# Reordered loads, GLU groups and convolutions in the first projection stage of a hybrid attention and convolution layer

**Profile.** One profiled execution on the slowest core, in us unless ns is written; L12 is line 12 of the kernel. 1 busy time (PEld: TensorE's weight loads), 2 busy tenths in 40 slices (PEclk: granted clock), 3 DMA queues, 4 the chain that ended last, 5 costly groups with the idle time before them and its releaser, 6 DMA issues.

```text
span 1256.9 us, 21435 instructions; the slowest of 8 cores (1250.4 to 1256.9 us)
## 1 busy us (share of the span) xinstructions
PE 1169.6 (93%) x7900; PEld 646.7 (51%) x7900; DVE 577.9 (46%) x1270; ACT 377.5 (30%) x495; POOL 102.1 (8%) x196
## 2 busy tenths in 40 slices
PE   1878998899999999998999998999999999999996
PEld 1444554686444458765767544544444444444442
DVE  5654677414843322357554676633333333331443
ACT  3523444322011013555555555411111111111211
POOL 0110101010100110000000000110111011000000
PEclk9989999899999999999999999999999999999998
DMA  7858798245373363022020224353664586406633
GB/s 192 228 107 192 171 209 167 65 70 107 83 136 72 74 126 91 27 42 52 27 60 27 60 35 68 44 93 67 101 98 75 97 134 107 89 7 167 201 145 123
DMA packets 51365, 126.85 MB, mean 101 GB/s; under 512 B 5824, under 2 KB 12096, under 8 KB 48064
## 3 DMA queue, kind: packets, MB, share of 16 engines
q0 software_dynamic: 27648, 62.93, 31.8%
q1 hardware_dynamic: 23328, 62.44, 16.0%
q10 hardware_dynamic: 288, 0.11, 0.0%
HBM read 171.33 MB, written 17.04 MB: 150 GB/s over the span
## 4 chain that ended last, share of the span: by engine, by line
PE 82%; DVE 7%; DMA 4%; issue 3%; ACT 3%; SPq 0%; DVEq 0%; ACTq 0%
PE ps L1116 18%; PE ps L680 13%; PE ps L648 13%; PE ps L1165 9%; PE ps L516 5%; PE ps L797 5%; PE ps L1126 4%; PE ps L1120 4%; PE ps L768 3%; PE ps L885 3%; PE ps L562 2%; DMA r<-usc 2%; DVE zoz L841 1%; PE ps L477 1%; DMA r<-xo 1%
## 5 line engine op out<-in xcount | busy, mean ns | idle before, releaser
L1116 PE MATMUL ps<-hTo,wring 128*128 128x512 bf16 x1024 | 226.2, 379 | 0.0
L172 POOL DMA_DIRECT2D wring<-wp x176 | 93.4, 544 | 945.4 <-PE ps L768 305.8
L1116 PEld LDWEIGHTS ps<-hTo,wring 128*128 128x128 bf16 x1024 | 100.2, 98 | 120.6
L778 ACT ACTIVATE r<-ps 128x1024 bf16<-128x1024 f32 (+1 forms) x128 | 122.7, 967 | 89.8 <-PE ps L768 84.8
L516 PE MATMUL ps<-hTo,wring 128*128 128x384 bf16 x768 | 135.6, 339 | 13.6 <-ACT hTo L431 5.2
L1133 ACT ACTIVATE zoz<-zoz 128x512 f32<-128x512 f32 x64 | 40.2, 629 | 279.2 <-DVE zoz L1131 279.2
L648 PE MATMUL ps<-wring,hTo 128*128 128x256 bf16 x1024 | 120.4, 273 | 1.2 <-PE ps L768 1.2
L797 PE MATMUL ps<-r 128*128 128x129 bf16 x1216 | 101.5, 221 | 17.4 <-DVE small L821 7.8
L516 PEld LDWEIGHTS ps<-hTo,wring 128*128 128x128 bf16 x768 | 76.7, 101 | 71.3 <-issue 26.8
L680 PE MATMUL ps<-hTo,wring 128*128 128x512 bf16 x512 | 111.8, 379 | 0.0
L648 PEld LDWEIGHTS ps<-wring,hTo 128*128 128x128 bf16 x1024 | 96.5, 98 | 20.5 <-issue 9.7
(11 more groups left out here) (129 smaller groups left out, 1134.1 us busy)
## 6 DMA issues: line engine op xcount, KB each, us to landing
wring<-wp POOLq DMA_DIRECT2D x176, 256.0 KB, 7.1
r<-usc SPq DMA_DIRECT2D x32, 287.2 KB, 5.8
zoz<-xt SPq DMA_DIRECT2D x16, 512.0 KB, 6.5
hTx<-wop POOLq DMA_DIRECT2D x8, 1024.0 KB, 15.9
hTo<-xr SPq DMA_DIRECT2D x8, 1024.0 KB, 7.2
out<-hTo SPq DMA_DIRECT2D x16, 512.0 KB, 3.1
r<-xo SPq DMA_DIRECT2D x10, 768.0 KB, 8.7
ks<-r SPq DMA_DIRECT2D x32, 128.0 KB, 2.3
```

The source lines that it names most:

```text
L172: eng.dma_start(out=it[1][0], in_=it[1][1]).then_inc(self.dsem[it[2]], 16)
L778: t.op('act', lambda e: e.activation(out=et[:, :, 0:w], in_=src, func=AF.Exp, scale=0.125), reads=[('ps', pb), ('ps', pb + 1)], writes=[(' ...
L1116: t.op('pe', lambda e, dc=dc, k=k, w=w, o=o, cs=cs, tg=tg: e.matmul(o[k], lhsT=w[:, dc, cs], rhs=rhs512(dc, tg), start=(dc == 0), stop=(dc ...
```

**Timings so far.**

| | before |
|---|---|
| median of 3 runs | 1262.53 us (1262.22 to 1278.6) |
| profiled execution: its time / its span on the slowest core | 1258.71 us / 1256.9 us |
| spans of the eight cores | 1250.4 to 1256.9 us |
| granted TensorE clock of the cores | 0.984 to 0.986 |
| TensorE busy | 1169.6 us (93%) |
| VectorE / ScalarE / GpSimd busy | 577.9 / 377.5 / 102.1 us |
| chain that ended last | TensorE 82%, VectorE 7%, DMA 4%, issue 3%, ScalarE 3% |
| HBM read / written | 171.33 / 17.04 MB |

**Computes.**

```python
h = rms_norm(x, norm_pre_w, 1e-6)
q, k, v, z_a, u_glu, z_c, ga, gc = split(h @ w_in)       # 4 x 1024 | 2 x 1024 | 1024 | 2 x 2048
# branch A: differential attention, 8 heads, causal, partial rotary
o = diff_attention(rotary(q), rotary(k), v, lam)
o = rms_norm(o, subln_w, 1e-5) * (1 - lam_init) * silu(z_a)
y_attn = o @ w_o_attn
# branch B: Conformer convolution
u = u_glu + b_glu
u = u[..., :1024] * sigmoid(u[..., 1024:])               # GLU
u = causal_depthwise_conv(u, w_dw, width=31) + b_dw
u = silu(layer_norm(u)) * silu(z_c)
y_conv = u @ w_pw2 + b_pw2
m = sigmoid(ga) * y_attn + sigmoid(gc) * y_conv
out = x + rms_norm(m @ w_out, norm_post_w)
```

**Change tried.** The third weight panel is asked for together with the second, ahead of x chunks 8 to 11, and the waits that order these transfers are on earlier chunks. glu_mm(0, 0) is emitted ahead of the first factor spread; glu_mm(2, 0) and (2, 1) ahead of the groups with g = 2. The convolutions come one behind every three GLU matmul groups from cc = 3 on (five of them), and the last three among the za units. The 17 steps on the other half's x come in the 15 groups from cc = 3 on, two in three of those groups. The eight diagonals of the other half's factors have buffers of their own (in place of wdg) and are built at once ahead of unit 14, and spread ahead of unit 15. A stop flag in the attention gets another condition.

```diff
-LAST = {0: 2, 1: 2, 12: 14, 13: 14}
+LAST = {0: 2, 1: 2, 2: 2, 12: 14, 13: 14}
...
+        dgx = [f32v(r1, 17920 + 512 * k, 128) for k in range(8)]
...
         def oth_factors():
+            for i in range(8):
+                t.op('dve', lambda e, i=i: e.tensor_scalar(out=dgx[i], in0=ident, scalar1=rcol[:, 8 + i:9 + i], scalar2=1024.0, op0=ALU.mult, op1=ALU.mult),
+                     reads=['cb', 'rcolx'], writes=[('dgx', i)])
+
+        def oth_spread():
             for hh in range(2):
                 for i in range(4):
-                    diag(rcol[:, 8 + 4 * hh + i:9 + 4 * hh + i], 'rcolx', 4 * hh + i)
-                    spread(4 * hh + i, 7 - hh, 128 * i)
+                    t.op('pe', lambda e, i=i, hh=hh: e.matmul(bank(7 - hh, 128, 128 * i), lhsT=onesf, rhs=dgx[4 * hh + i], start=True, stop=True),
+                         reads=['onesf', ('dgx', 4 * hh + i)], writes=[('ps', 7 - hh)], sig=(i == 3))
...
-                    end = last and k == 1 and c == 1
+                    end = last and c == 1 and (k == 1 or (1, sub) not in todo)
...
-        wait_for('pool', [('xs', 2)])
+        wait_for('pool', [('xs', 1)])
         load_upto(0)
-        wait_most('sp', 0)
+        wait_for('sp', [('W', 0, 1)])
         for i in range(4, 8):
             x_load(i)
-        wait_for('pool', [('xs', 6)])
-        load_upto(1)
-        wait_most('sp', 1)
+        wait_for('pool', [('xs', 5)])
+        load_upto(2)
         for i in range(4):
-            own_run(i, i == 3)
+            own_run(i)
+        wait_for('sp', [('W', 2, 1)])
+        for i in range(4):
             x_load(8 + i)
-        wait_for('pool', [('xs', 2)])
-        load_upto(2)
...
         own_sums(0)
+        glu_mm(0, 0)
         own_factors(0)
-        glu_mm(0, 0)
-        for i in range(4, 8):
-            own_run(i, i == 7)
-            if i == 5:
-                glu_ev(0, 0)
+        own_run(4)
+        own_run(5)
+        glu_ev(0, 0)
+        own_run(6)
+        own_run(7)
...
-        wait_most('sp', 2)
+        wait_for('sp', [('xs', 2)])
         for i in range(3):
             xt_load(i)
         glu_mm(0, 1)
         own_sums(1)
         glu_mm(1, 0)
         own_factors(1)
-        own_run(8, False)
         glu_ev(0, 1)
-        own_run(9, False)
         glu_mm(1, 1)
         glu_ev(1, 0)
-        own_run(10, False)
+        glu_mm(2, 0)
         glu_ev(1, 1)
-        own_run(11, True)
+        own_run(8)
+        glu_mm(2, 1)
+        own_run(9)
+        glu_ev(2, 0)
+        own_run(10)
+        own_run(11)
+        glu_ev(2, 1)
...
         glu_mm(0, 2)
         own_sums(2)
         glu_mm(1, 2)
@@
         glu_ev(0, 2)
         shift_load(0)
         wd_build(0)
+        glu_mm(2, 2)
         glu_ev(1, 2)
-        nx = 0
-        for cc in range(2, 8):
-            for g in range(3):
-                glu_mm(cc, g)
-                if g == (2 if cc == 2 else 1):
-                    conv(cc - 2)
-                    shift_load(cc - 1)
-                    wd_build(cc - 1)
-                glu_ev(cc, g)
-                if cc == 2 and g == 0:
-                    own_cols()
...
-                if 0 < nx <= 16:
-                    oth_sum(nx - 1)
-                    if nx + 2 < 16:
-                        xt_load(nx + 2)
-                if nx < 16:
-                    oth_half(nx)
-                nx += 1
-        zb = Banks([0, 1, 2, 3])
-        conv(6)
-        shift_load(7)
-        wd_build(7)
+        own_cols()
...
+        glu_ev(2, 2)
...
+        for n, (cc, g) in enumerate((cc, g) for cc in range(3, 8) for g in range(3)):
+            glu_mm(cc, g)
+            if n % 3 == 1:
+                next_conv()          # conv(c), then shift_load(c + 1) and wd_build(c + 1)
+            glu_ev(cc, g)
+            for _ in range(2 if n in (2, 5, 8) else 1):
+                if nx[0] <= 16:
+                    oth_run()        # oth_sum, xt_load and oth_half, as before
...
         oth_sums()
...
-        za_unit(0, 0, zb)
-        za_unit(0, 1, zb)
-        oth_factors()
-        conv(7)
-        zb = Banks([0, 1, 6, 7])
-        for u in range(2, 4):
-            za_unit(0, u, zb)
-        for g in range(1, 4):
-            for u in range(4):
-                za_unit(g, u, zb)
+        zb = Banks([0, 1, 2, 3])
+        for n in range(16):
+            if n in (3, 8, 13):
+                next_conv()
+            if n == 14:
+                t.handover([('wdg', 0), ('wdg', 1)], [('dgx', k) for k in range(8)])
+                oth_factors()
+            if n == 15:
+                oth_spread()
+            za_unit(n // 4, n % 4, zb)
```

More of the change, by code:

```diff
@@ L905, in wait_most, with own_run @@
             wait_for(e, [('W', slot, 2)])
-        for i in range(4):
-            x_load(i)
-        wait_for('pool', [('xs', 2)])
-        load_upto(0)
-        wait_most('sp', 0)
-        for i in range(4, 8):
-            x_load(i)
-        wait_for('pool', [('xs', 6)])
-        load_upto(1)
-        wait_most('sp', 1)
-        def own_run(i, last):
+        def own_run(i):
             own_half(i)
@@ L922, in own_run @@
                 own_sum(i - 1)
-            if last:
+            if i % 4 == 3:
                 own_sum(i)
         for i in range(4):
-            own_run(i, i == 3)
+            x_load(i)
+        wait_for('pool', [('xs', 1)])
+        load_upto(0)
+        wait_for('sp', [('W', 0, 1)])
+        for i in range(4, 8):
+            x_load(i)
+        wait_for('pool', [('xs', 5)])
[3 more added lines that the diff above has]
+        wait_for('sp', [('W', 2, 1)])
+        for i in range(4):
             x_load(8 + i)
-        wait_for('pool', [('xs', 2)])
-        load_upto(2)
         t.dma('sp', cfs[:, CF_A:CF_N], cf_d[:, CF_A:CF_N], writes=['cfB'], key='cfB')
         own_sums(0)
+        glu_mm(0, 0)
         own_factors(0)
-        glu_mm(0, 0)
-        for i in range(4, 8):
-            own_run(i, i == 7)
-            if i == 5:
-                glu_ev(0, 0)
+        own_run(4)
[3 more added lines that the diff above has]
+        own_run(7)
         t.handover([('xs', 6), ('xs', 7)], [('xso', k) for k in range(3)] + [('Sx', k) for k in range(4)])
-        wait_most('sp', 2)
+        wait_for('sp', [('xs', 2)])
         for i in range(3):
@@ L945, in build @@
         own_factors(1)
-        own_run(8, False)
         glu_ev(0, 1)
-        own_run(9, False)
         glu_mm(1, 1)
         glu_ev(1, 0)
-        own_run(10, False)
+        glu_mm(2, 0)
         glu_ev(1, 1)
-        own_run(11, True)
+        own_run(8)
[5 more added lines that the diff above has]
+        glu_ev(2, 1)
         t.handover([('xs', k) for k in range(6)], [('s1', 0), ('s1', 1), ('s2', 0), ('s2', 1)] + [('yT', cc, th) for cc in range(8) for th in range(2)])
-        t.handover([('xsq', k) for k in range(2)], [('uT', cc, g) for cc in range(2, 8) for g in range(3)])
+        t.handover([('xsq', k) for k in range(2)], [('uT', 2, 2)] + [('uT', cc, g) for cc in range(3, 8) for g in range(3)])
         glu_mm(0, 2)
@@ L962, in build, with oth_run, next_conv @@
         wd_build(0)
+        glu_mm(2, 2)
         glu_ev(1, 2)
-        nx = 0
-        for cc in range(2, 8):
-            for g in range(3):
-                glu_mm(cc, g)
-                if g == (2 if cc == 2 else 1):
-                    conv(cc - 2)
-                    shift_load(cc - 1)
-                    wd_build(cc - 1)
-                glu_ev(cc, g)
-                if cc == 2 and g == 0:
-                    own_cols()
-                    t.handover([('So', k) for k in range(3)], ['ysq', ('zat', 0)])
-                if 0 < nx <= 16:
-                    oth_sum(nx - 1)
-                    if nx + 2 < 16:
-                        xt_load(nx + 2)
-                if nx < 16:
-                    oth_half(nx)
-                nx += 1
-        zb = Banks([0, 1, 2, 3])
-        conv(6)
-        shift_load(7)
-        wd_build(7)
+        own_cols()
+        t.handover([('So', k) for k in range(3)], ['ysq', ('zat', 0)])
+        nx = [0]
+        def oth_run():
+            if nx[0] > 0:
+                oth_sum(nx[0] - 1)
+                if nx[0] + 2 < 16:
+                    xt_load(nx[0] + 2)
+            if nx[0] < 16:
+                oth_half(nx[0])
+            nx[0] += 1
+        glu_ev(2, 2)
+        nc_ = [0]
+        def next_conv():
+            c = nc_[0]
+            nc_[0] += 1
+            conv(c)
+            if c + 1 < 8:
+                shift_load(c + 1)
+                wd_build(c + 1)
+        for n, (cc, g) in enumerate((cc, g) for cc in range(3, 8) for g in range(3)):
[6 more added lines that the diff above has]
+                    oth_run()
+        assert nx[0] == 17
         t.op('dve', lambda e: e.tensor_scalar(out=sublnw, in0=sublnw, scalar1=1.0 - LAM_INIT, scalar2=None, op0=ALU.mult),
@@ L993, in build @@
         t.handover([('ta', 0), ('ta', 1)], [('zat', 1)])
-        za_unit(0, 0, zb)
-        za_unit(0, 1, zb)
-        oth_factors()
-        conv(7)
```

(10 more changed lines are left out.)

**Estimate beforehand.** TensorE was taken to bound the kernel, without a gap from 245 us on and with waits before it. Terms 5 + 7 + 5 - 1 = 16 us gave 1246.5 us, range 1235 to 1258 us.

**After the run.** The kernel needs nearly the same time, 0.26% less.

| | before | after |
|---|---|---|
| median of 17 runs each | 1262.53 us | 1259.87 us |
| ratio to before | | 0.9974, 95% interval 0.9964 to 0.9984 |
| profiled execution: time / span of the slowest core | 1258.71 / 1256.9 us | 1259.89 / 1258.3 us |
| spans of the eight cores | 1250.4 to 1256.9 us | 1248.3 to 1258.3 us |
| TensorE busy | 1169.6 us | 1171.3 us |

The kernel became 2.7 us faster (0.26%), where 16 us were forecast. The two profiled executions differ by 1.4 us the other way; they are one execution each, on different slowest cores (4 and 1), so stretches are compared here by their parts, not by the two spans.

The account below looks back on a forecast made before the run.

Parts of the forecast that it names:

- premise: Whole kernel: from 245 us on TensorE runs without a gap, so time won before that point reaches the end.
- The first stretch: GLU groups (2,0), (2,1) fill the 5.2 us x-chunk wait; hTo's third part some 6 us later; net gain about 5 us.
- The diagonals: Other half's eight spreads: all ready, 3.3 us replaces a 2.28 us wait and 6.48 us of matmuls; 5 us gained.
- The waits for shifted copies: Convolutions: each copy has three groups, some 16 us, to land; 7.7 us of waits go; 7 us gained.
- The steps on the other half's x: Other half's x chunks come four per three groups instead of three, transfer engines at 0.93 busy share; 1 us lost.
- a rival: Late chunks stall ScalarE and VectorE, evacuations hold PSUM banks; about 1278 us; no own chance, slower by over 2%: 0.04.

**Why the prediction was wrong.**

The forecast was 16 us faster (1246.5 us, range 1235 to 1258 us); measured were 2.7 us. It was the sum of four terms. Its premise, that time won before 245 us reaches the end, held: from the first matmul of the statistics to the end the profiled cores took 962.7 us before and 963.4 us after (TensorE is not without gaps there, as the prediction read it, but idles 32 to 33 us in either kernel).

**The first stretch, +5 us: right in kind, and too small.** Two GLU groups were moved ahead of the groups that need the last x chunks. I expected these chunks to be ready some 6 us later, so that part of the gain would be lost. ScalarE was done with the last of them at 73.3 us in place of 71.9 us, only 1.4 us later. TensorE ran four groups on end from 56.44 us (128 matmuls in 22.64 us) with no wait among them, and reached group (3,0) 9.5 us earlier, net of one convolution (8.3 us on the mean of the eight cores).

**The diagonals, +5 us: right.** Spreading took 1.95 us and no wait, against 6.48 us and a wait of 2.28 us: 6.8 us. The stretch from the sums over the other half's columns to the statistics became 7.2 us shorter, net of two convolutions (5.4 us on the mean of the cores).

**The waits for shifted copies, +7 us: failed for the first convolution.** The step "each shifted copy now has three groups, some 16 us, to land" counted from where the copies stand in the program. They wait for their block's store: asked for at 89.1 us, it had landed at 97.7 us, and the last of the copies behind it took 12.95 us, where it took 7.69 us before. Weight panel 5 had been asked for at 95.2 us, before the change at 105.9 us. With panel 5 held until these copies had landed, the wait was 0.7 us in place of 6.3 us and the kernel took 1254.99 us, some 5 us less. The later waits of 4.3 and 3.0 us did go, so the waits fell by 1.4 us in all. The Trainium skill says, under Key Constraints of "Trainium Kernel Development and Optimization", that transfers issued from different engines' queues all run on the same 16 DMA engines and interleave. The 12.95 us with the panel in flight, and the 6.93 us that the last copy took with the panel held, agree.

**The steps on the other half's x, -1 us: the term that decided the outcome; it measured about -12 us.** I priced them as extra bytes on the transfer engines. They are a chain of their own: fetch into one of three buffers, scale, square, sum, in program order with the convolutions' outputs and the GLU evacuations on ScalarE and VectorE, up to the column sums that TensorE must do next. From its first scaling to those sums the chain took, on the slowest core, 124 us before and 119 us after; 116 us with one step per group, 112 us with panel 5 held, 113 us with these two together, 121 us with one step behind each of 18 groups, 113 us with five buffers, and 124 us in the kernel before with the change's placing of the steps. In the kernel before, the groups set this pace: TensorE waited only 1.5 us for evacuations meanwhile, and not at the sums. That the chain is the limit is shown where TensorE had no more groups to do: it waited for the last step 11.5 us with one step per group, and 13.8 us with panel 5 held as well. How short the chain can be made is not shown.

The 9.5 us that TensorE won lie ahead of the place where the change lets the chain begin (103.9 us, before 98.2 us), so they turned into waits: for evacuations where steps come in pairs (11.2 us between group (3,0) and the sums, before 1.5 us), or, with one step per group, at the sums (11.5 us). Part of the loss is clock: behind the three long waits three times 64 GLU matmuls took 5.7 us more than before.

That this is the main cause is shown from both sides. The new placing of the steps alone, put into the kernel before, made it 12.5 us slower (1276.28 us). The old spacing, one step behind each of 18 groups, put into the kernel after, made it 12 us faster (1246.80 us, ratio to before 0.9877). On the mean of the eight cores, the stretch from group (3,0) to the sums grew by 12.8 us net of one convolution, to 121.1 us; the old spacing took it down by 11.6 us, to 109.5 us, and holding panel 5 by 4.6 us. Together that is more than was lost, so the two effects need not add, and they were not run together. The 1246.80 us stand beside the forecast of 1246.5 us by accident: the first convolution still waited 10.1 us there.

The prediction named a rival: saturated transfers bring the x chunks late, ScalarE and VectorE stall in order, and evacuations hold the PSUM banks. The last two links are what the traces show; the price was wrong (3 us on each of nine triples of work, where the 15 groups make five and the waits came at three places), and the first stretch's gain was not lost. The first link holds in part only: with five buffers no instruction waited for a chunk, and only 6 us came back, with 11.3 us of evacuation waits left. What remained, where it was followed, was a chain of ScalarE and VectorE work. How the 6 us split between an early start of the fetches and a deeper ring was not tried.

**What to carry to other kernels.**

When groups are moved ahead on the busiest engine, look at what the other engines did beside these groups: work that was spread under them must move with them, or the time won in front comes back as a wait at the first place that needs it. Time such a side chain from its first instruction to the one that consumes it, in the trace of before; here busy shares of 69% on VectorE and 46% on ScalarE and a transfer share of 0.93 did not tell whether it could be squeezed. A transfer that is asked for as soon as its buffer is free can delay one that is needed sooner; hold the one with more time left.

**What the runs showed of the hardware.**

- A wait on TensorE can cost more than its length. Behind 6.26 us of waiting a convolution took 6.23 us in place of 3.66 us, at a mean granted clock of 0.58; behind 2.3 to 6.0 us 64 GLU matmuls took 12.2 to 12.9 us in place of 10.56 us, at 0.81 to 0.86, which is between the 2.4 GHz level (1.00) and the 1.2 GHz level (0.50). The waits of 0.3 to 0.9 us before the change were followed by 10.56 us. The length of the wait alone does not decide it: with five buffers, 64 GLU matmuls behind a wait of 3.84 us took 10.56 us at 1.00.
- The last of the first convolution's four shifted copies landed in 7.69 us before, in 12.95 us with four transfers of panel 5 asked for 2.5 us ahead of them, and in 6.93 us with those held back.
